# Norm sums by GpSimd and TensorE, and the router's logits ahead of the token transposes

**Profile.** How to read it: one execution, slowest core, us unless ns; L and a number is a source line. 1 busy time by engine, 2 the same in 40 slices (tenths; PEclk the granted TensorE clock), 3 DMA queues, 4 the chain that set the end, 5 groups by cost and what they waited for, 6 DMA issues and landing times.

```text
span 1323.4 us, 40419 instructions
## 1 busy us (share of the span) xinstructions
PE 1225.4 (93%) x19184; PEld 918.4 (69%) x19184; DVE 354.2 (27%) x641; ACT 228.7 (17%) x307; POOL 17.8 (1%) x33
## 2 busy tenths in 40 slices
PE   4999999999989799999999999998779999999675
PEld 4889999999979768986555666664445666665343
DVE  3658664555454431001100000010001010001022
ACT  2434352333332210011000001000000000000001
POOL 0200000000000000000000000000000000000100
PEclk8999999999999799999999999999999999999999
DMA  9957678654556779999999999999999999999993
GB/s 387 356 188 285 270 298 330 260 178 176 188 223 257 285 280 405 403 410 429 424 426 425 424 425 424 425 424 427 426 425 425 425 419 417 415 414 415 425 425 165
DMA packets 44149, 470.73 MB, mean 356 GB/s; under 512 B 5140, under 2 KB 7736, under 8 KB 9544
## 3 DMA queue, kind: packets, MB, share of 16 engines
q1 hardware_dynamic: 42192, 462.83, 85.1%
q0 software_dynamic: 1392, 4.89, 1.1%
q10 hardware_dynamic: 392, 0.35, 0.1%
HBM read 463.99 MB, written 4.06 MB: 354 GB/s over the span
## 4 chain that ended last, share of the span: by engine, by line
PE 79%; DMA 16%; DVE 2%; issue 1%; ACT 1%; ACTq 0%; SPq 0%; POOL 0%; DVEq 0%; POOLq 0%
PE ps L485 78%; DMA raw<-moe_stream 14%; DMA raw<-dense_stream 1%; DMA hT<-in_norm_g 1%; DVE w_lo L1286 1%; PE ps L596 0%; ACT w_hi L1096 0%; PE ps L498 0%; PE ps L670 0%; DVE hT L1374 0%; DVE xT L1405 0%; ACTq L1108 0%; DVE tok L1814 0%; PE ps L908 0%; DVE xT L1535 0%
## 5 line engine op out<-in xcount | busy, mean ns | idle before, releaser
L485 PE MATMUL ps<-raw,hg 128*32 128x256 f32 x9408 | 522.3, 381 | 28.3 <-DMA raw<-moe_stream 28.3
L485 PEld LDWEIGHTS ps<-raw,hg 128*32 128x32 f32 x9408 | 326.7, 110 | 216.0 <-DMA raw<-moe_stream 22.3
L485 PE MATMUL ps<-rnd,w_hi 128*128 128x256 f32 x1632 | 299.8, 286 | 7.4 <-DVE rnd L1386 4.3
L485 PE MATMUL ps<-raw,arena 128*32 128x256 f32 x4704 | 265.2, 383 | 20.7 <-DMA raw<-moe_stream 20.7
L485 PEld LDWEIGHTS ps<-rnd,w_hi 128*128 128x128 f32 x1632 | 256.6, 194 | 11.4 <-issue 7.4
L485 PEld LDWEIGHTS ps<-raw,arena 128*32 128x32 f32 x4704 | 167.4, 111 | 114.1 <-issue 17.9
L485 PE MATMUL ps<-rnd,w_lo 128*128 128x256 f32 x816 | 232.5, 285 | 0.0
L1741 DVE TENSOR_TENSOR arena<-ps,arena 64x768 f32<-64x768 f32 (+1 forms) x48 | 41.3, 860 | 644.7 <-ACT arena L1209 644.7
L485 PEld LDWEIGHTS ps<-rnd,w_lo 128*128 128x128 f32 x816 | 158.1, 194 | 0.0
L1286 DVE TENSOR_TENSOR w_lo<-raw,w_hi 128x2048 fp32r<-128x2048 f32 x53 | 121.2, 2291 | 111.2 <-ACT w_hi L1096 111.2
L1209 ACT ACTIVATE arena<-ps 64x768 f32<-64x768 f32 (+1 forms) x56 | 40.4, 722 | 631.9 <-PE ps L485 631.9
(11 more groups left out here) (175 smaller groups left out, 402.9 us busy)
## 6 DMA issues: line engine op xcount, KB each, us to landing
raw<-moe_stream SPq DMA_DIRECT2D x168, 2048.0 KB, 22.3
raw<-dense_stream SPq DMA_DIRECT2D x101, 1024.0 KB, 7.9
y_rows<-arena SPq DMA_DIRECT2D x20, 96.0 KB, 13.0
out<-tok SPq DMA_DIRECT2D x2, 512.0 KB, 3.3
arena<-dft_constants POOLq DMA_DIRECT2D x1, 640.0 KB, 9.8
tok<-in_x_prompt SPq DMA_DIRECT2D x1, 512.0 KB, 4.6
tok<-in_x_sample SPq DMA_DIRECT2D x1, 512.0 KB, 5.7
arena<-bias_table POOLq DMA_DIRECT2D x1, 512.0 KB, 11.4
```

Source lines behind the costliest of these rows:

```text
L485: return pe.matmul(out, lhsT, rhs, start=first, stop=last, **kw)
```

**Starting point.**

| | before |
|---|---|
| median of 3 runs | 1326.77 us (1325.58 to 1328.07) |
| profiled execution | 1325.2 us, span 1323.4 us |
| TensorE busy | 1225.4 us, 93% |
| VectorE, ScalarE, GpSimd busy | 354.2, 228.7, 17.8 us |
| mean granted TensorE clock | 0.98 |
| DMA | 470.73 MB, mean 356 GB/s |
| chain that ended last | PE 79%, DMA 16%, DVE 2%, issue 1% |

**Computes.**

```python
def rmsnorm(x, g):
    xf = x.astype(jnp.float32)
    y = xf * lax.rsqrt(jnp.mean(xf * xf, axis=-1, keepdims=True) + RMS_EPS)
    return (y * g.astype(jnp.float32)).astype(x.dtype)
...
    for l in range(DEPTH):
        i = l // 2
        sh1, sc1, g1, sh2, sc2, g2 = adaln(cvec, ada_w[l], ada_b[l])
        h = rmsnorm(x, norm1_g[l]) * (1 + sc1) + sh1
        if l % 2 == 0:
            mix, kv = mixer_ab(h, w_in[i], conv_w[i], w_out[i], functools.partial(attend, i))
            kvs.append(kv)
        else:
            mix = fourier_mix(h, fourier_w[i])
        x = x + g1 * mix
        h = rmsnorm(x, norm2_g[l]) * (1 + sc2) + sh2
        if l % 2 == 0:
            ff = swiglu(h, ffn_w1[i], ffn_w3[i], ffn_w2[i])
        else:
            ff = moe(h, router_w[i], router_b[i], moe_w1[i], moe_w3[i], moe_w2[i])
        x = x + g2 * ff
    return rmsnorm(x, final_g), kvs
```

**Patch.** GpSimd adds the squares of chunks 0 to 5 in place, each into the next, and TensorE sums chunk 5 (which then holds six), 6 and 7, 24 matmuls instead of 64. In the third norm the product of the conditioning vector stands ahead of the sum instead of inside it, and its result is taken ahead of the mean square. At the router the logits of all chunks come first, and all transposes behind them.

```diff
+ADDED = KT - 3
...
-        def norm_sum(k, unit=None):
+        def norm_sum(k):
 
             b = bank()
-            at = turn[0]
-            ada_bank = bank() if unit else None
-            for c in range(KT):
-                pe.wait_ge(sq_done, KT * k + c + 1)
+            for c in range(ADDED, KT):
+                if c == ADDED:
+                    pe.wait_ge(sq_added, ADDED * (k + 1))
+                else:
+                    pe.wait_ge(sq_done, KT * k + c + 1)
                 for g in range(NG):
                     for j in range(STRIPS):
                         rows = slice(STRIP * j, STRIP * (j + 1))
                         last = mm(b[rows, g:g + 1], hT[:, c, g * P + STRIP * j:g * P + STRIP * (j + 1)], ones[:, 0:1],
-                                  c == 0 and g == 0, c == KT - 1, skip_group_check=True)
-                if k == 0 and c == 0:
+                                  c == ADDED and g == 0, c == KT - 1, skip_group_check=True)
+                if k == 0 and c == ADDED:
                     last.then_inc(e_used, CREDIT)
-                if c == KT - 1:
-                    done(last, at - 1)
-                    norm_turn.append(at)
-                if unit:
-                    if c % 4 == 0:
-                        w = ada_weights(unit[0], c // 4, signals[0] + 2)
-                    block_ = ada_block(ada_bank, w, c // 4, c % 4)
-                    if c == 3:
-                        block_.then_inc(whole_used, 1)
-            if unit:
-                done(block_)
+            done(last)
+            norm_turn.append(turn[0])
...
                 if at_chunk:
                     at_chunk(c)
+                    continue
                 for g in range(NG if c < 4 else 1):
                     turn_tokens((c,), g)
-            pe.wait_ge(h_scaled, KT * (k + 1))
+            if at_chunk:
+                for g in range(NG):
+                    turn_tokens(range(4), g)
+                turn_tokens(range(4, KT), 0)
             turn_tokens(range(4, KT), 1)
...
-        pe.wait_ge(ffn_added, 2 * max(turn[0] % ROT + 1, (turn[0] + 1) % ROT + 1))
-        norm_sum(2, (1, 4))
+        pe.wait_ge(ffn_added, 2 * (turn[0] % ROT + 1))
+        ada_products(1, 4)
         pe.wait_ge(ffn_added, KT)
+        norm_sum(2)
         ada_products(1, 5, lambda: norm_rows(2))
...
     def _(pool):
+        def add_squares(k):
+
+            for c in range(1, ADDED + 1):
+                pool.wait_ge(sq_done, KT * k + c + 1)
+                if c > 1:
+                    pool.wait_ge(sq_added, ADDED * k + c - 1)
+                pool.tensor_tensor(hT[:, c, :], hT[:, c, :], hT[:, c - 1, :], ALU.add).then_inc(sq_added, 1)
+
...
+        add_squares(0)
         round_h(0)
...
         pool.wait_ge(in_dft, 16)
+        add_squares(1)
         round_h(1)
+        add_squares(2)
+        add_squares(3)
         pool.wait_ge(evac_done, at_turn["router"])
...
         coefs(2)
+        ada_rows_out()
         mean_square()
         scale_rows(2)
         ada_rows_out()
-        ada_rows_out()
```

More of the change, by code:

```diff
@@ L339, in _build @@
     mods_done = sem("mods_done")
-    sq_done = sem("sq_done")
+    sq_done, sq_added = sem("sq_done"), sem("sq_added")
     std_ready = sem("std_ready")
```

**Estimate beforehand.** Where the change acts TensorE was taken to set the pace, with the expert part behind it bound by its loads. First norm -1, third -0.5 and router -3 gave -4.5 us: 1322.3 us, range 1317 to 1327.

**Effect.** The edit saved 0.5% of the run time.

The changed kernel took 1320.04 us (median of 6 runs, 1319.51 to 1321.94), against 1327.42 us for the kernel before (6 runs, 1325.17 to 1330.59). The ratio is 0.995, with an interval of 0.9939 to 0.9961.

A forecast was written before the change was run, and what follows sets the result against it.

The forecast's parts named there:

- The first expert's start reaches the end in full: Expert part, bound by its loads: whatever brings the first expert forward should reach the end in full.
- the loads stand nearly still from 462 to 475 us: Expert part: its loads nearly stop, at 168 GB/s, until the first expert frees buffers.
- Fewer tiny matmuls shorten the waits for instructions: TensorE's 3.16, 1.52 and 3.25 us stands (first norm, third, ahead of router), read as instruction waits: shorter bursts remove or shorten them.
- Logits first saves little by itself: Router: the new order only moves the routing chain on VectorE, already hidden by the ada product; little saved by itself.
- The router's term, 3 us: Ahead of the router: shorter burst of tiny matmuls saves most of TensorE's 3.25 us wait, -3 us.
- GpSimd's adds, estimated at 0.6 us each: Norm sums: five adds in a row, 3 us in all; about 1 us delay in first and third norm, hidden in second and fourth.
- The first norm's term, -1 us: First norm: -1 us, with the sum delayed about 1 us by GpSimd's adds, inside the old idle time.
- The third norm's term, -0.5 us: Third norm: -0.5 us, with its 1.52 us wait removed or shortened and the sum delayed about 1 us.

**Why the prediction was right, and where its terms were off.**

**The main cause** of the 0.5% is that TensorE no longer runs out of instructions behind the norm sums, above all ahead of the router. Before, the fourth norm sum was 64 tiny matmuls; TensorE stopped in the middle of the ada product (of the conditioning vector) behind it for 3.25 us, until 1.6 us after the next 16 KB of its instructions had landed, and logits and transposes then ran for 9.3 us at a granted clock of 0.52 (near the level of 1.2 GHz). With 24 matmuls that wait is gone, logits and transposes take 7.4 us at a clock of 0.84, and the gather of the first expert starts at 456.2 in place of 461.7 us. With nothing but 40 unread matmuls put back into each sum the wait returned (3.22 us), the stretch from the ada product to the gather went from 18.0 back to 23.4 us (23.1 before), and the kernel took 1331.2 us, where the kernel before took 1327.9. Not all of that loss is the router's: of the 11.0 us between the traces of that kernel and the changed one 5.4 arise there and 5.1 in the first norm, where the adds on GpSimd and the wait for instructions stood one behind the other.

**That the sum came so near is in part luck.** In the traces the router brought 5.1 us where 3 had been forecast, and everything ahead of it 0.4 us where 1.5 had been forecast. The 0.4 us are what was left of larger gains and losses, which the forecast did not have.

**The first expert's start reaches the end in full**, as predicted: from its gather to the end of the span it was 861 to 862 us in all six kernels traced. The forecast's reading that the loads stand nearly still from 462 to 475 us holds only for the later part: before the change they moved 422 GB/s up to 466 us, 119 up to 470, and 3 up to 475.

**Fewer tiny matmuls shorten the waits for instructions**: right. Those that ended 1.3 to 1.6 us after a block of instructions had landed fell from 11.0 to 1.0 us (of 12.3 and 2.2 us of waits without a releaser). What the prediction left as a reading is borne out by these packets and by counts: the first wait comes after 221 matmuls in the kernel before, in the changed one and in the one with the matmuls put back.

**Logits first saves little by itself**: right. Alone it left the time at 0.999 (0.9977 to 1.0004); together with the sums it brought 0.5 of the 5.1 us to the gather, and the kernel without it took 0.991 (0.9878 to 0.9941) of the time before, not more than the changed kernel's 0.995. Whether the new order costs something, as these two medians suggest, was not settled.

**The router's term, 3 us, was mis-sized.** It measured 5.1 us. The forecast took the wait alone and left the low clock where it was, though its own rows showed it. From the ada product to the start of the logits it is now 2.8 in place of 5.8 us, which is the 3 us of the forecast; logits and transposes take 7.4 in place of 9.3 us, and what follows is 0.2 us shorter. The clock was the missing term, with some 2 us. It went with the wait at the router: logits and transposes ran at 0.52, 0.52 and 0.57 in the three kernels that had it (the kernel before, that kernel with only the order changed, the changed kernel with the 40 matmuls put back), and at 0.84, 0.72 and 0.71 in the three that had not (the changed kernel, that kernel with the old order, that kernel with its code shifted). That such a wait by itself brings the low clock is not shown: behind the wait of 3.11 us in the third norm before the clock was full (the line shows length, busy time and number by engine, granted clock, DMA share, GB/s).

```profile
381.22:384.00 2.78, 2.31 (x22) 1.87 (x21) 1.57 (x8) 2.28 (x5) 0.00 (x0) 1.00 0.96 404
```

**GpSimd's adds, estimated at 0.6 us each, measured 0.735 us** (median), and with the hand-over from add to add a chain of five took 4.20 us in the first norm where 3 had been put down. A single-input cast of the same shape takes 0.40 us, VectorE's two-input product 0.42 us. The Trainium skill, page "GPSIMD Engine Reference", section "Engine selection", puts two-input elementwise work at about twice VectorE's time; the trace agrees roughly, with 0.735 against 0.416 us, 1.8 times. As forecast, the chain was hidden where the chunks come slowly and lay inside an old wait in the first norm. In the third it set the sum: TensorE stood 2.46 us for it.

**The first norm's term, -1 us, came to -0.4 us** (its output began at 36.25 in place of 36.64 us): the sum itself came 3.1 us later, and the wait for instructions behind it shrank from 3.2 to 1.0 us. By the second norm nothing of the gain was left: the last residual sums ahead of it came at 161.50 in place of 161.08 us, and the first layer's products had begun at a granted clock of 0.51 in place of 0.65 (up to 43.3 us).

**The third norm's term, -0.5 us, came to -0.2 us, and the stage behind it lost over 2 us.** From the residual sums to the end of the transposes it took 14.4 in place of 14.6 us. But the Fourier products behind it ran at a clock of 0.75 in place of 1.00, and the 2.5 us by which the changed kernel was ahead at the third norm had shrunk to 0.4 us at the fourth. The clock in that stage is not the change's alone: the kernel before with only the order changed fell to 0.73 there too, and was 3.4 us later at the fourth norm than the traced execution of before, with the same code.

**What stays open.** The 2.5 us by which the changed kernel was ahead at the third norm (at the second it was 0.4 us behind) come from one place, the start of the dense layer's products, where one weight load took 8.5 in place of 10.0 us on the chain of waits; TensorE then waited 0.9 in place of 2.4 us and kept its clock (1.00 in place of 0.66 over 5 us). All kernels with 64 matmuls in each sum had 9.9 to 10.0 us, the three with 24 had 8.5 to 8.7 us; why was not tried. The medians differ by 7.4 us (interval 5.2 to 8.1), the traced executions by 5.1 us.

**What to carry to other kernels.**

Short matmuls cost instructions, not only array time. Where the weights' stream fills the queues, count TensorE's instructions between two places, suspect every idle time in the middle of a product that has no releaser, and look whether a packet of instructions landed shortly before its end. Move sums off TensorE where they come in bursts (spreading them between long matmuls was not tried here); a chain of adds on GpSimd serves if its inputs come slowly, and costs its full length where they come at once. Price such a wait with the clock behind it: here 3 us of waiting went with some 2 us more.

**What the runs showed of the hardware that was not expected.**

All 13 waits of TensorE in the middle of a product ended 1.3 to 1.6 us after a packet of 16 KB of instructions had landed. Such a block came about 6 us after the one ahead of it had begun (6.3 us in the third norm; 6.0 us ahead of the router, counted back over 261 records) while the DMA share was 0.93 to 1.03. A pause of 3.25 us was followed by more than 9 us at a granted clock of 0.52, though TensorE was busy throughout; one of 3.11 us in the same execution was followed by 2.8 us at 1.00.
